# Moving HGRN and differential-attention steps in one issue order, splitting the wait on stick-breaking keys, and loading the Silu table by hand

**Profiler page.** How to read it: one execution, slowest core, us unless ns; L and a number is a source line. 1 busy time by engine, 2 the same in 40 slices (tenths; PEclk the granted TensorE clock), 3 DMA queues, 4 the chain that set the end, 5 groups by cost and what they waited for, 6 DMA issues and landing times.

```text
span 629.2 us, 10892 instructions; the slowest of 8 cores (626.3 to 629.2 us)
## 1 busy us (share of the span) xinstructions
PE 602.2 (96%) x4318; PEld 553.4 (88%) x4318; DVE 277.6 (44%) x574; ACT 232.0 (37%) x507; POOL 191.5 (30%) x186
## 2 busy tenths in 40 slices
PE   4799999999999999999999999999999899999996
PEld 5799897889999888889999888988899899999995
DVE  3875304444673166677600011256542225444544
ACT  4643133443222165665611111121523125444445
POOL 0000082222040577677640400121100211445542
PEclk9999999999999999999999999999999999999999
DMA  8862136000020131121001231887779999999000
GB/s 249 260 218 68 69 119 216 34 34 34 1 68 1 73 135 34 34 67 35 2 30 39 87 115 67 221 329 232 206 229 328 327 314 339 348 307 342 39 1 34
DMA packets 25729, 89.48 MB, mean 142 GB/s; under 512 B 2968, under 2 KB 3992, under 8 KB 25680
## 3 DMA queue, kind: packets, MB, share of 16 engines
q1 hardware_dynamic: 25680, 88.80, 43.5%
HBM read 88.24 MB, written 0.54 MB: 141 GB/s over the span
## 4 chain that ended last, share of the span: by engine, by line
PE 82%; DVE 9%; ACT 3%; DMA 3%; issue 2%; SPq 0%; ACTq 0%; DVEq 0%
PE ps L1481 26%; PE ps L430 15%; PE ps L432 15%; PE ps L431 15%; DMA conv<-in_conv 2%; PE ps L1584 1%; PE ps L1738 1%; PE ps L1594 1%; DVE xr L1365 1%; DVE xr L1390 1%; PE ps L1759 1%; PE ps L1490 1%; PE ps L1685 1%; PE ps L1659 1%; DMA xr<-in_x 1%
## 5 line engine op out<-in xcount | busy, mean ns | idle before, releaser
L430 PE MATMUL ps<-W,hT 128*128 128x256 f32 x368 | 107.2, 291 | 2.7 <-ACT v_plain L866 2.3
L432 PE MATMUL ps<-W,hT 128*128 128x256 f32 x368 | 104.5, 284 | 0.0
L431 PE MATMUL ps<-W,hT 128*128 128x256 f32 x368 | 104.5, 284 | 0.0
L765 POOL TENSOR_SCALAR W<-raw 128x1024 fp32r<-128x1024 f32 x20 | 21.5, 1074 | 188.5 <-PE ps L432 188.5
L430 PE MATMUL ps<-hT,W 128*128 128x512 f32 x192 | 77.0, 401 | 0.0
L432 PE MATMUL ps<-hT,W 128*128 128x512 f32 x192 | 76.1, 396 | 0.0
L431 PE MATMUL ps<-hT,W 128*128 128x512 f32 x192 | 76.0, 396 | 0.0
L430 PEld LDWEIGHTS ps<-W,hT 128*128 128x128 f32 x368 | 70.3, 191 | 4.5 <-ACT v_plain L866 2.7
L431 PEld LDWEIGHTS ps<-W,hT 128*128 128x128 f32 x368 | 70.0, 190 | 0.4 <-issue 0.2
L432 PEld LDWEIGHTS ps<-W,hT 128*128 128x128 f32 x368 | 69.9, 190 | 0.0
L1481 PEld LDWEIGHTS ps<-h_own,raw 128*128 128x128 f32 x480 | 56.2, 190 | 2.6 <-issue 2.3
(11 more groups left out here) (270 smaller groups left out, 1209.4 us busy)
## 6 DMA issues: line engine op xcount, KB each, us to landing
raw<-in_weights SPq DMA_DIRECT2D x82, 512.0 KB, 8.0
raw_w<-in_weights SPq DMA_DIRECT2D x35, 512.0 KB, 13.3
raw_k<-in_weights SPq DMA_DIRECT2D x23, 512.0 KB, 15.0
xr<-in_x SPq DMA_DIRECT2D x8, 512.0 KB, 9.5
raw_a<-in_weights SPq DMA_DIRECT2D x8, 512.0 KB, 16.2
da_bias<-bias_rows SPq DMA_DIRECT2D x4, 448.0 KB, 9.3
raw_v<-in_weights SPq DMA_DIRECT2D x2, 512.0 KB, 16.5
sb_mask_raw<-in_sb_masks SPq DMA_DIRECT2D x1, 580.0 KB, 5.9
```

Source lines behind the costliest of these rows:

```text
L430: eng.matmul(out, a_hi, b_hi, start=start, stop=False, skip_group_check=True)
L431: eng.matmul(out, a_hi, b_lo, start=False, stop=False, skip_group_check=True)
L432: return eng.matmul(out, a_lo, b_hi, start=False, stop=stop, skip_group_check=True)
L765: return pool.tensor_scalar(out_ap, in_ap, 1.0, 0.0, ALU.mult, ALU.add)
```

**Starting point.**

| what | value |
| --- | --- |
| time, median of 3 | 632.18 us (631.92 to 686.36) |
| time of the profiled execution | 631.94 us |
| its span, slowest core | 629.2 us (cores: 626.3 to 629.2) |
| granted TensorE clock, by core | 0.995 to 1.0 |
| TensorE (PE) busy | 602.2 us, 96% |
| VectorE (DVE) busy | 277.6 us, 44% |
| ScalarE (ACT) busy | 232.0 us, 37% |
| GpSimd (POOL) busy | 191.5 us, 30% |

**Reference program.**

```python
h = _rmsnorm(x, attn_norm_w[l])
(hq, hf, hi, hg, sq, sk, sv, dq, dk, dv, gate_logits) = _split_cols(h @ w_in[l])
y_a = hgrn2_mixer(hq, hf, hi, hg, lb_all[l], hgrn_onorm_w[l]) @ w_hgrn_out[l]     # gated linear recurrence
y_b = stick_breaking_mixer(sq, sk, sv) @ w_sb_out[l]
y_c = diff_attention_mixer(dq, dk, dv, diff_lambda[l], ...) @ w_diff_out[l]       # softmax 1 - lam * softmax 2
x = x + (g_a * y_a + g_b * y_b + g_c * y_c) @ w_out[l]
x = x + conv_glu_ffn(_rmsnorm(x, ffn_norm_w[l]), w_up[l], conv_w[l], conv_b[l], w_down[l])
return _rmsnorm(x, final_norm_w)

# conv_glu_ffn: u = conv_b + sum(shifted(h @ w_up) * conv_w); gate, val = split(u); (silu(gate) * val) @ w_down
# stick_breaking_mixer, per block of 128 queries:
#   z = q @ k.T * dh**-0.5; log_1mb = where(mask, log_sigmoid(-z), 0)
#   later = reversed cumsum(log_1mb) - log_1mb; w = exp(log_sigmoid(z) + later); out = w @ v
```

**Change tried.** The mathematics stays. In the HGRN stage, the state and halo steps of the last head move from parts 27 and 37 to 30 and 41, the turn of the last head from 17 to 20, the product of the diagonal (`hg_diag_mm`) from 34 to 39, and every product of a level (`hg_mm`) with the preparation that follows it two parts later. In differential attention each `da_turn` of the first three heads moves three gaps later, and the first logits of the next head one gap later; the other steps keep their places. The stick-breaking logits of the first four key tiles of a head pair wait for the first half of its keys alone, and the fifth tile waits for the second half. The Silu table is loaded by hand behind the exponential of the second norm.

```diff
@@ make_order
-    levels = [(24, ("hg_diag",)), (30, ("hg_prep", 0)), (34, ("hg_diag_mm",)), (38, ("hg_prep", 1))]
+    levels = [(24, ("hg_diag",)), (30, ("hg_prep", 0)), (38, ("hg_prep", 1)), (39, ("hg_diag_mm",))]
     for l in range(LEVELS):
-        levels.append((46 + 7 * l, ("hg_mm", l)))
+        levels.append((48 + 7 * l, ("hg_mm", l)))
         if l + 2 < LEVELS:
-            levels.append((46 + 7 * l, ("hg_prep", l + 2)))
-    levels += [(92, ("hg_inter",)), (99, ("hg_inter_mm",)), (102, ("hg_intra_mm",)),
+            levels.append((48 + 7 * l, ("hg_prep", l + 2)))
+    levels += [(94, ("hg_inter",)), (100, ("hg_inter_mm",)), (102, ("hg_intra_mm",)),
                (102, ("fin", HG, 0)), (110, ("fin_mm", HG)), (110, ("fin", HG, 1))]
     run(parts_of(*[("V", (SB, g, i)) for g in range(2) for i in range(NT)]),
-        [(3, ("hg_state", 2)), (17, ("hg_halo", 2)), (17, ("hg_turn", 3))] + levels[:1]
-        + [(27, ("hg_state", 3))] + levels[1:3] + [(37, ("hg_halo", 3))] + levels[3:])
+        [(3, ("hg_state", 2)), (20, ("hg_halo", 2)), (20, ("hg_turn", 3))] + levels[:1]
+        + levels[1:2] + [(30, ("hg_state", 3))] + levels[2:4] + [(41, ("hg_halo", 3))] + levels[4:])
...
-          (9, ("da_turn", 0))]
+          (12, ("da_turn", 0))]
     for u in range(1, HEADS):
-        da += [(9, ("da_logits", u, 0)), (6, ("da_logits", u, 1)), (5, ("da_exp", u)), (6, ("da_pv", u - 1)),
-               (10, ("da_comb", u)), (9, ("da_turn", u))]
+        da += [(7, ("da_logits", u, 0)), (5, ("da_logits", u, 1)), (5, ("da_exp", u)), (6, ("da_pv", u - 1)),
+               (10, ("da_comb", u)), (12, ("da_turn", u))]
@@ ScalarE, norm2
                     act.activation(r2[:], r2[:], ACT.Exp, scale=-0.5).then_inc(s["r2_ok"], 1)
+                    act.preload_act_table_set(SILU_SET)
@@ TensorE, stick
                     if j == 0:
                         out_wait(pe, g_of("Q", SB, u))
                         pe.wait_ge(s["mask_ok"], 1)
+                        out_wait(pe, g_of("K", SB, u, 0))
+                    if j == NT // 2:
                         out_wait(pe, g_of("K", SB, u, 1))
```

More of the change, by code:

```diff
@@ L52 @@
 EXP_LN = "natural_log_exp_and_others"
+SILU_SET = "silu_and_others"
 CHUNK = P
```

**Predicted.** The prediction took TensorE as the bound, busy 602.2 of 629.2 us. Its terms, 1.1 + 0.2 + 0.9 + 0.3 = 2.5 us, led from 632.2 to 629.7 us; it predicted 629.8 us, from 627.6 to 632.2.

**Outcome.** The kernel needs nearly the same time, 0.43% less.

The changed kernel takes 629.95 us (median of 7 runs, 628.97 to 630.64); the kernel before, in the same session, 632.60 us. Two of its seven runs were in the chip's slower state, at 686 us, and without them its median is 632.18 us. The ratio is 0.9957, with a 95% interval from 0.9946 to 0.9969: faster by 0.43%, or 2.7 us (2.0 to 3.4). The medians of 632.18 and 629.95 us differ by 2.2 us, which lies in that interval.

What follows compares the result with a forecast made beforehand.

Steps and rivals of the forecast that it cites:

- HGRN, 1.1 us forecast: HGRN stage: halo step four parts later removes its 0.6 us wait; levels two parts later cover 0.65 of 1.3 us.
- Stick-breaking, 0.2 us forecast: Stick-breaking: first logits issue earlier, but ScalarE takes them only after copying the second half of keys; about 0.2 us won.
- Differential attention, 0.9 us forecast: Differential attention: three turns wait 1.7 us in total; each gets three gaps, about 0.3 us of other matmuls; 0.9 us won.
- The mechanism that the prediction had in mind: Differential attention: other matmuls, three gaps or about 0.3 us per turn, fill TensorE's waits before three turns.
- Silu, 0.3 us forecast: Silu table load, 1.28 us, delays only later bank releases; moved to where ScalarE is idle, about 0.3 us won.
- The way to the other side: Delayed levels and turns push ScalarE and VectorE work into evacuations, weight transfers come no earlier; new waits outweigh old, about 633.5 us.

**Why the total was right and two of its four terms were wrong.**

The prediction gave 629.8 us, from 627.6 to 632.2; measured were 629.95. TensorE does bound the kernel, and the gain is time in which it had stood before steps placed too early. The change has four parts: later HGRN steps, a split wait for the stick-breaking keys, other gaps in differential attention, and the Silu table loaded by hand. The main cause of the measured 2.7 us (2.0 to 3.4) is two of them: the HGRN moves took 1.2 us off their stage (91.60 to 90.40, and the same 90.40 with these moves alone), and the split wait for the stick-breaking keys took about 1.0 us off its stage (206.35 to 205.40, and 205.30 with that split alone). Together that is 2.2 us. What may be left, about half a microsecond, lies within the interval and in stretches that vary by more than that from core to core.

- **HGRN, 1.1 us forecast: right in size, with two readings off.** The prediction took the 0.6 us wait to be ahead of the halo product that moves four parts, and the 1.3 us wait to be for the argument of a level, of which two parts would cover 0.65; it put 0.6 and 0.65 together as about 1.1. The stage gave 1.2 us. The halo product that waited is another one, the third head's, which the same edit moves three parts, from 17 to 20; the one moved from 37 to 41 had not waited. It gave 0.76 us, counted from the start of the matmul before it. The wait at the level was for VectorE's copy of an earlier level's product out of PSUM; the argument had been ready 0.96 us before that copy ended (183.07 and 184.03). Two parts are 0.71 us here (six matmuls, 0.12 us apart), which is nearly what the halo product had given, so TensorE came to the level's product 76.1 us after the first turn of HGRN in either kernel. The stop fell from 1.42 to 0.92 us because the copy ended earlier in the stage, 76.9 us after the first turn instead of 77.4 (on core 1 the first turn is at 105.83 and 106.67, the copy's end at 182.72 and 184.03). So the two parts of delay made up for the time that TensorE no longer stood at the halo product, and the 0.50 us is the earlier copy; that it came near the 0.65 forecast is in part luck. Which of the moves brought the copy forward is not shown, as no run made one of them alone.

- **Stick-breaking, 0.2 us forecast: the mis-sized term, by five times.** The prediction said that ScalarE takes the first logits only after it has copied the second half of the keys, so most of the waiting stays. The step that failed is that ScalarE's copy holds the logits: with the change the copy ended at 217.36, 0.61 us before TensorE even began them at 217.97, and ScalarE then stood idle for 1.28 us until they came. What had held TensorE was VectorE's step behind that copy, the low half of the second half's keys. TensorE is the bound, and it gained as soon as it could issue the logits and go on with the projection parts behind them. The prediction also took 0.6 us of waits for keys from the list of waits. That list counts from the recorded end of the matmul before, 0.40 us after its start, while the next one could have started after 0.24 us; each of the three stops was 0.36 us, 1.1 us together, and all three are gone. Another 0.5 us went at the triangular sums, and 0.8 us came back at the products with the values, which TensorE now reaches before their weights are ready.

- **Differential attention, 0.9 us forecast: wrong, it gave nothing.** The step that failed was reading the code. A pair such as `(12, ("da_turn", 0))` looks as if the turn came 12 gaps after the step before it. But a step's place is `sum(gap for gap, _ in da[:i])`, which leaves out its own gap, so a gap lies behind its step. The description of the change has this wrong too: it says that each turn of the first three heads moves three gaps later. (It also leaves out that the third head's halo product moves from part 17 to 20.) In the issue order, counted in parts:

```
                     before            after
da_comb 1, 2, 3      824  865  906     824  865  906
da_turn 0 to 3       793  833  874  915   793  833  874  915
da_logits 1-3, h=0   801  842  882     803  844  885
da_logits 1-3, h=1   809  850  891     810  851  892
```

  The turns stayed where they were; only the logits behind them moved, and no wait of TensorE was named at those. The three waits of the turns are 1.7 us in total before and after on core 1 (1.2 to 1.7 on the eight cores before, 1.2 to 1.9 after), and the stage was 69.70 us before, 69.55 with this part alone. The mechanism that the prediction had in mind exists: with three gaps moved from behind the second to fourth turn to ahead of it, so that 11 or 12 parts stand between the softmax difference and the turn instead of 9, the stage fell to 68.30 us, 1.4 us less, more than the 0.9 forecast.

- **Silu, 0.3 us forecast: wrong, nothing.** The load, 1.28 us, came off ScalarE's path at the first Silu, but TensorE's only wait there, 0.65 us, ends at the convolution of the first tile, which does not need Silu. The step that failed is that the later bank releases cost TensorE something. The load did delay one, to 523.47, but TensorE came to that bank only at about 524.8, and it ran the 48 matmuls behind its wait in 5.64 us with the load in place and without it. The MLP is 116.10 us before and after, and 116.15 with this part alone. The prediction had read the wait rightly and then added 0.3 us for waits that no row showed.

- **The sum.** The forecast of 2.5 us was 1.1 + 0.2 + 0.9 + 0.3; the stages gave 1.2 + 1.0 + 0 + 0 = 2.2 us, the difference of the medians of 632.18 and 629.95 us. The total held because one term that was too small stood against two that should have been zero. That is luck and not a confirmed sum.

- **The way to the other side** was that delayed steps push work into what follows, or that saturated transfers do not come earlier, for 633.5 us. Something like the first half happened in small, though from the earlier logits and not from a delayed step: the 0.8 us given back at the products with the values, in the run with the split wait alone too. For the second, the output stage kept its wait for two transfers ahead of the output projection's sums on some cores, from nothing to 1.7 us before and to 1.4 us after, but grew by only 0.3 us in the median, within its spread.

What stays open: the differential-attention gaps by themselves measured 0.27% slower (0.11 to 0.43), with no stage of their trace to account for it (a first wait of up to 1.4 instead of 1.2 us would be 0.2 of the 1.7 us, and eight weight transfers may be issued one part later, which no run tried by itself), and the whole change without them was not faster than with them (0.9970, 0.9945 to 0.9994, against 0.9957, 0.9946 to 0.9969).

**What to carry to other kernels.**

Print the order that a schedule yields, before and after, and compare the places of the steps; a list of gaps or offsets is easily read one step off. On a bound TensorE, take the cost of a stop as start minus the start before minus the normal spacing, since the listed wait is short by what the recorded end of a pipelined matmul overlaps the next. When a whole change gives the forecast total, cut the trace into stages at the same instructions and check each term, for terms that miss in opposite directions hide each other; a stage such as HGRN here, equal to 0.1 us on eight cores, tells a 1 us effect that the time of the slowest core cannot.

**What the runs showed of the hardware.**

About half of the longest of the three waits of the differential-attention turns, 1.1 us on core 1 of the kernel before, comes with a slow operation that has next to nothing to do. In VectorE's timeline the negation of two columns took 2.03 us, where its shortest took 0.17, beside an addition on GpSimd:

```profile
433.06 2.03 DVE L1329 TENSOR_SCALAR small<-small 128x2 f32<-128x2 f32 x1
```

```profile
432.98 2.08 POOL L781 TENSOR_TENSOR da_bias<-da_bias,da_pad 128x896 f32<-128x896 f32 x1 [7.78 <-DMA da_bias<-bias_rows]
```

The two end within 0.03 us of each other (435.09 and 435.06). The cores make the comparison. On cores 3 and 4 of the same run this operation and the one ahead of it took 0.16 to 0.17 us, and TensorE's wait was 0.62 us; on cores 0, 1, 2, 5 and 6 one of the two took 1.5 to 2.0 us beside the addition on GpSimd, and the wait was 0.7 to 1.1 us. So 0.62 us of the wait is the chain's own, and up to 0.5 us goes with the overlap. The same is seen in HGRN, ahead of the copy for which TensorE stood 1.26 us. Two VectorE operations that take 0.67 and 0.42 us at their shortest took 2.81 us (from 176.45) and 2.62 us (from 180.45) beside these:

```profile
176.32 2.38 POOL L775 TENSOR_TENSOR W<-raw,W 128x1024 fp32r<-128x1024 f32 x1
180.25 2.53 POOL L775 TENSOR_TENSOR W<-raw,W 128x1024 fp32r<-128x1024 f32 x1
```

The Trainium skill, page "SBUF — State Buffer", section "SBUF: two separate sides", says that VectorE, in some of its operations, and GpSimd lock a shared pair of ports: whichever starts first has it for the whole instruction, and the other blocks. The rows agree with that, as GpSimd started first each time and VectorE ended 0.03 to 0.56 us after it, but no run here moved GpSimd's work, so the cause is read and not shown.

ScalarE's table load cost it 1.31 us in all: the activation ahead of it ended at 520.73 and Silu began at 522.04. The Trainium skill, page "ScalarE: Activation LUTs", section "What ACT_TABLE_LOAD costs", gives about 1.28 us for the load and another 1.38 us for a drain. The trace has the first and no such time beside it here; the measurement decides.

The wait before the output projection's first sum varies from nothing to 2.8 us between cores and runs with every kernel here. VectorE waits there for one semaphore that counts two transfers: `x_own`, which the sum adds, and `conv`, the convolution weights that only the MLP needs. On 62 of the 64 cores traced the one that ended the wait was `conv`. On core 1 of the kernel before `x_own` had landed at 499.53, `conv` landed at 501.97, 13.7 us after its issue into queues at a DMA share of about 1.0, and the sum followed:

```profile
502.05 0.89 DVE L1165 TENSOR_TENSOR x<-ps,x_own 128x130 f32<-128x130 f32 x4 [7.21 <-DMA conv<-in_conv]
```

A semaphore of its own for `x_own` would have let the sum begin 2.4 us earlier there, which is more than the 1.7 us that TensorE stood; no run tried it.

On two cores with such a wait, of 1.98 us and of 2.75 us, the granted clock was below 1.0 around it, at a mean of 0.83 over 10 us, as it stood at the lower of its two levels, 1.2 of 2.4 GHz, for part of them. On cores with waits of 1.7 to 2.7 us in other places it stayed at 1.00. A stop of 2 us can so cost the slowest core almost 4: on the core with 1.98 us the stretch to the second norm took 37.1 us, against 33.2 on cores without the wait.
